# A hybrid attention and state-space decoder layer: feature tiles in halves on two PSUM banks, and the state-space stage, attention and late modulation tiles in a new order

## The diff under test

The order of the items changes, and with it the order of the weights, the banks and the places in memory. A feature tile is computed as two halves of 24 matmuls, each into one bank (banks 0 and 1 in turn), and each half is copied out by itself. Banks 2 and 3 now belong to the state-space stage, which moves between the key tiles and the first value tiles; its last matmuls (add) and the store of the states move from behind the output projection to there. Attention and the cached values stand between and behind the value tiles, and ada 12 to 23 come behind the third value tile, with their broadcast rows (mod 6 to 11) going through bank 7, which the turn and pv items use as well. Some buffers of the state-space stage move to other places in `arena`, `modbc` moves into it.

```diff
 MIDDLE = [
-    ("dt", 0), ("x", 0), ("ada", 8), ("ada", 9), ("x", 1), ("own", "q"), ("mod", 4), ("dt_sum", 0), ("ada", 10), ("turn_q", 0), ("dt_sum", 1),
-    ("x", 2), ("ada", 11), ("K", 0), ("dt_sum", 2), ("x", 3), ("mod", 5), ("turn_t", 0), ("ada", 12), ("K", 1), ("ada", 13), ("x", 4), ("mod", 6),
-    ("ada", 14), ("K", 2), ("x", 5), ("ada", 15), ("conv", 5), ("K", 3), ("own", "C"), ("mod", 7), ("ada", 16), ("K", 4), ("ada", 17),
-    ("own", "z"), ("turn_c", 0), ("mod", 8), ("ada", 18), ("k", 0), ("ada", 19), ("K", 5), ("k", 1), ("mod", 9), ("ada", 20),
-    ("ada", 21), ("K", 6), ("k", 2), ("mod", 10), ("ada", 22), ("ada", 23), ("K", 7), ("k", 3), ("mod", 11), ("new", 0),
-    ("exp", 0), ("v", 0), ("att", 0), ("pv", 0), ("exp", 1), ("v", 1), ("turn_v", 0), ("exp", 2), ("att", 1), ("pv", 1), ("exp", 3), ("exp", 4),
-    ("v", 2), ("att_w", 0), ("att_t", 0), ("turn_v", 1), ("att", 2), ("pv", 2), ("v", 3), ("pv", 3), ("att_w", 1), ("att_t", 1), ("turn_v", 2),
+    ("dt", 0), ("x", 0), ("ada", 8), ("ada", 9), ("x", 1), ("own", "q"), ("mod", 4), ("dt_sum", 0), ("turn_q", 0), ("dt_sum", 1),
+    ("x", 2), ("ada", 10), ("K", 0), ("dt_sum", 2), ("x", 3), ("ada", 11), ("turn_t", 0), ("K", 1), ("mod", 5), ("x", 4), ("K", 2),
+    ("x", 5), ("K", 3), ("conv", 5), ("own", "C"), ("K", 4), ("own", "z"), ("turn_c", 0), ("K", 5), ("k", 0), ("cfm", 0), ("tok", 0), ("z", 0),
+    ("k", 1), ("tok", 1), ("K", 6), ("tok", 2), ("k", 2), ("tok", 3), ("K", 7), ("tok", 4), ("prep", 0), ("k", 3), ("seg", 0), ("new", 0),
+    ("decay", 0), ("state", 0), ("exp", 0), ("v", 0), ("y", 0), ("exp", 1), ("exp", 2), ("gate", 0), ("exp", 3), ("exp", 4),
+    ("v", 1), ("add", 0), ("turn_v", 0), ("pv", 0), ("att", 0), ("squares", 0), ("ssd", 0), ("pv", 1), ("store", 0),
+    ("v", 2), ("att_w", 0), ("att_t", 0), ("turn_v", 1), ("att", 1), ("pv", 2), ("ada", 12), ("ada", 13), ("att_v", 0), ("pv", 3), ("mod", 6),
+    ("ada", 14), ("ada", 15), ("v", 3), ("att_w", 1), ("att_t", 1), ("att", 2), ("att_v", 1), ("mod", 7), ("pv", 4), ("ada", 16), ("ada", 17),
 ]
 
 MIXERS = [
-    ("tok", 0), ("tok", 1), ("att", 3), ("att_w", 2), ("pv", 4), ("tok", 2), ("tok", 3), ("turn_v", 3), ("tok", 4), ("att_w", 3), ("pv", 5), ("att_v", 0),
-    ("att_t", 2), ("z", 0), ("seg", 0), ("att_v", 1), ("att_t", 3), ("decay", 0), ("pv", 6), ("state", 0), ("turn_vs", 0), ("split", 0), ("split", 1),
-    ("att_v", 2), ("y", 0), ("pv", 7), ("att_v", 3), ("gate", 0), ("pv", 8), ("squares", 0), ("pv", 9), ("o", 0), ("ssd", 0), ("mix", 1), ("split", 2),
-    ("norm", 0), ("split", 3), ("out_s", 0), ("mix", 0), ("low", 3), ("gain", 0), ("out_s", 1), ("out_s", 2), ("out_s", 3),
+    ("turn_v", 2), ("att_w", 2), ("att_t", 2), ("mod", 8), ("pv", 5), ("ada", 18), ("ada", 19), ("att", 3), ("turn_v", 3), ("mod", 9), ("pv", 6),
+    ("ada", 20), ("ada", 21), ("att_v", 2), ("att_w", 3), ("att_t", 3), ("mod", 10), ("pv", 7), ("ada", 22), ("ada", 23), ("turn_vs", 0), ("split", 0),
+    ("att_v", 3), ("pv", 8), ("mod", 11), ("split", 1), ("pv", 9), ("o", 0), ("mix", 1), ("split", 2), ("norm", 0), ("out_s", 0), ("split", 3),
+    ("out_s", 1), ("out_s", 2), ("mix", 0), ("low", 3), ("gain", 0), ("out_s", 3),
 ]
...
-for item_ in [("ada", j) for j in EARLY] + MIDDLE + TAIL:
+for item_ in [("ada", j) for j in EARLY] + MIDDLE + MIXERS + TAIL:
...
-TURNS = [i for i in MIDDLE + MIXERS if i[0].startswith("turn") or i[0] == "pv" and i[1] <= GROUPS]
+TURNS = [i for i in MIDDLE + MIXERS if i[0].startswith("turn") or i[0] == "pv" and i[1] <= GROUPS or i[0] == "mod" and i[1] >= 6]
+TURNED = [i for i in TURNS if i[0] != "mod"]
 BY_POOL = [FIRST[i] for i in (("x", 0), ("out", 1), ("out", 2), ("up", 0), ("up", 1))]
 PROJ = [i for i in MIDDLE if i[0] in ("own", "x", "k", "v", "dt")]
...
+FILLS = [(i, h) for i in PROJ for h in range(1 if i[0] == "own" else 2)]
+HALVES = [(i, h) for i, h in FILLS if i[0] in ("x", "k", "v") and (i[1] % 2 == 0 or h == 0)]
...
+        xw, btk, xdt = at(A_XP, 4, SH * SP_), at(A_XP + 2048, 5, GR * NS), at(A_XP + 3328, SH * SP_)
+        lg, csd = at(A_MB + 1024, SH, OWN), at(A_MB + 1024, SH, OWN, parts=SH)
+        cbT, yo, yg = at(A_MB + 1600, GR, OWN), at(A_MB + 1744, SH * SP_), at(A_MB + 2256, SH * SP_)
+        xwo, state = at(A_MB + 2768, SH * SP_), at(A_MB + 3280, SH * SP_)
+        h0T = sb("h0T", [P, SH * SP_])
+        modbc = at(A_MB, 4, D, parts=OWN)
...
-        def computed(eng, item):
+        def bank_of(item, half):
+
+            return bk[FILLS.index((item, half)) % 2]
+
+        def emptied(item, half):
+
+            return S(f"proj_sb{FILLS.index((item, half)) % 2}")
+
+        def computed(eng, item, half):
 
             kind, n = item
             if kind == "dt":
                 eng.wait_ge(S("dt_ps"), 1)
-            elif kind in ("x", "k", "v") and n % 2 == 0:
-                eng.wait_ge(S("even_ps"), [i for i in MIDDLE if i[0] in ("x", "k", "v") and i[1] % 2 == 0].index(item) + 1)
+            elif (item, half) in HALVES:
+                eng.wait_ge(S("half_ps"), HALVES.index((item, half)) + 1)
             else:
                 used(eng, FIRST[item] + max(len(slots_of(item)) - 1, 0))
...
         def projected(eng, item):
 
-            i = PROJ.index(item)
-            eng.wait_ge(S(f"proj_sb{i % 2}"), i // 2 + 1)
+            for fill, (i, half) in enumerate(FILLS):
+                if i == item:
+                    eng.wait_ge(S(f"proj_sb{fill % 2}"), fill // 2 + 1)
...
+            def free_bank(item, half):
+
+                fill = FILLS.index((item, half))
+                if fill >= 2:
+                    pe.wait_ge(S(f"proj_sb{fill % 2}"), fill // 2)
+                return bk[fill % 2]
...
+            def feat_half(item, half, w, c0):
+
+                b = free_bank(item, half)
+                for f in range(KT):
+                    for k, (w_, x) in enumerate(three(w, (hh, hl))):
+                        ins = mm(b[:, 0:HF], w_[:, f, c0:c0 + P], x[:, f, half * HF:(half + 1) * HF],
+                                 start=f == 0 and k == 0, stop=f == KT - 1 and k == 2)
                 return ins
 
...
                     for i in range(len(slots_of(item))):
                         s = FIRST[item] + i
                         ins = token_tile(b0[0:m, i * IT:(i + 1) * IT], parts(pe, s), (hh, hl), m0, m, range(KT), True, True)
                         ins.then_inc(used_sem[PLACE[s]], 1)
                 elif kind in ("x", "k", "v"):
                     s = FIRST[item]
-                    ins = feat_tile(item, parts(pe, s), n % 2 * P, P)
-                    if n % 2 == 0:
-                        ins.then_inc(S("even_ps"), 1)
-                    else:
-                        ins.then_inc(used_sem[PLACE[s]], 1)
+                    w = parts(pe, s)
+                    for half in range(2):
+                        done = S("half_ps") if (item, half) in HALVES else used_sem[PLACE[s]]
+                        feat_half(item, half, w, n % 2 * P).then_inc(done, 1)
                 elif kind == "dt":
                     pe.wait_ge(S("wdt_low"), 1)
                     w = [x[:, :].rearrange("p (k c) -> p k c", k=KT) for x in (wdt_h, wdt_l)]
-                    feat_tile(item, w, 0, SH).then_inc(S("dt_ps"), 1)
...
 
                     pe.wait_ge(S("part_sb"), n + 1)
-                    if n > 4:
-                        pe.wait_ge(S("mod_sb"), n - 4)
-                    mm(bk[6][0:OWN, :], cst[:, K_KBC:K_KBC + OWN], part[:, :], start=True, stop=True).then_inc(S("mod_ps"), 1)
+                    if n == 5:
+                        pe.wait_ge(S("mod_sb"), 1)
+                    b = bk[6] if n < 6 else turn_bank(item)
+                    mm(b[0:OWN, :], cst[:, K_KBC:K_KBC + OWN], part[:, :], start=True, stop=True).then_inc(S("mod_ps"), 1)
...
                         ins.then_inc(S("turn_ps"), 1)
                     if n == 1:
 
-                        pe.wait_ge(S("mod_sb"), 8)
...
                     pe.wait_ge(S("rcomb"), n + 1)
                     if n:
                         pe.wait_ge(S("ptc"), n)
+                    else:
+                        pe.wait_ge(S("state_ready"), 2)
                     for t in range(4):
-                        ins = mm(bk[4][:, t * OWNP:(t + 1) * OWNP], att_p[:, n % 2, t * P:(t + 1) * P],
+                        ins = mm(bk[2][:, t * OWNP:(t + 1) * OWNP], att_p[:, n % 2, t * P:(t + 1) * P],
                                  rcomb[:, n % 2, :], start=True, stop=True)
                     ins.then_inc(S("att_t"), 1)
                 elif kind == "att_v":
 
-                    pe.wait_ge(S("b_tok"), 5)
+                    pe.wait_ge(S("state_ready"), 2)
                     pe.wait_ge(S("ptc"), n + 1)
                     turned(pe, ("turn_v", n))
                     for t in range(4):
...
                     t0, m = (n * P, min(P, PRE - n * P)) if n < 4 else (PRE, OWN)
                     if n == 0:
-                        pe.wait_ge(S("proj_sb0"), (len(PROJ) + 1) // 2)
```

(113 more changed lines are left out.)

80 lines of the change are left out of this document (33 added, 47 removed).

## The program it belongs to

```python
def _layer(x, mods, lw, attend, conv_prefix, h0, chunk, lam_init):
    ...
    sh1, sc1, ga1, sh2, sc2, ga2 = mods
    h = _rmsnorm(x, g_mix) * (1 + sc1) + sh1
    proj = h @ w_in
    q, k, v, z, xbc, dt_raw = jnp.split(proj, SPLITS, axis=-1)
    ...
    o = attend(q, k, v)
    att = _diff_combine(o, _diff_lambda(lq1, lk1, lq2, lk2, lam_init), subln_g, lam_init)
    xbc_act, conv_state = _causal_conv(xbc, conv_prefix, conv_w, conv_b)
    ssd, h_T = _ssd_branch(xbc_act, z, dt_raw, h0, dt_bias, a_log, d_skip, ssd_norm_g, chunk)
    mix = jnp.concatenate([att, ssd], axis=-1).astype(x.dtype) @ w_out
    x = x + ga1 * mix
    h2 = _rmsnorm(x, g_ffn) * (1 + sc2) + sh2
    u = jax.nn.relu(h2 @ w_up)
    x = x + ga2 * ((u * u) @ w_down)
    return x, k, v, conv_state, h_T.astype(x.dtype)
```

## The kernel as it stood

| | |
|---|---|
| time, median of 3 runs | 405.0 us (404.74, 405.0, 405.99) |
| span of the profiled execution, slowest core | 402.8 us (cores 393.9 to 402.8) |
| TensorE busy | 340.3 us, 85% |
| VectorE, ScalarE, GpSimd busy | 58%, 44%, 25% |
| DMA | 98.49 MB, mean 245 GB/s |
| chain that ended last | TensorE 67%, DMA 12%, VectorE 11%, issue 4%, ScalarE 2%, GpSimd 2% |

### Profiler output for the unedited kernel

The page is one execution under the profiler, slowest core; times in us unless marked ns, Lnnn a source line. Parts: engine busy times, 40 slices in busy tenths (PEclk is TensorE's granted clock), DMA queues, the critical chain, the costliest instruction groups (busy, mean ns, idle before and its releaser), DMA issues.

```text
span 402.8 us, 7495 instructions; the slowest of 8 cores (393.9 to 402.8 us)
## 1 busy us (share of the span) xinstructions
PE 340.3 (85%) x2830; PEld 275.4 (68%) x2830; DVE 234.1 (58%) x335; ACT 177.8 (44%) x239; POOL 102.5 (25%) x91
## 2 busy tenths in 40 slices
PE   1866599979996899999999499748529999999993
PEld 0732377777663587668888377538429999999992
DVE  2037666578676342216422612965869877877882
ACT  1413244425356334134432225050436888786651
POOL 1000575004354504532045433430811000000000
PEclk9996679989999599999999957967958999999998
DMA  7999998695988996897736951450843999999930
GB/s 186 327 336 338 317 325 211 202 306 183 308 309 269 310 336 236 255 342 228 275 107 181 282 179 55 156 210 0 264 154 114 329 309 317 334 337 338 346 142 29
DMA packets 18582, 98.49 MB, mean 245 GB/s; under 512 B 3735, under 2 KB 3996, under 8 KB 9076
## 3 DMA queue, kind: packets, MB, share of 16 engines
q1 hardware_dynamic: 12708, 79.98, 60.1%
q0 software_dynamic: 5840, 18.04, 15.4%
HBM read 96.87 MB, written 1.14 MB: 243 GB/s over the span
## 4 chain that ended last, share of the span: by engine, by line
PE 67%; DMA 12%; DVE 11%; issue 4%; ACT 2%; POOL 2%; SPq 1%; DVEq 0%; ACTq 0%; POOLq 0%
PE bank L535 27%; PE bank L527 11%; PE bank L528 10%; DMA ring<-in_weights 7%; PE bank L473 4%; DMA pages<-in_pages_k,idx 3%; DMA pages<-in_pages_v,idx 2%; POOL pages L439 2%; PE bank L645 2%; PE bank L477 2%; PE bank L556 2%; DVE arena L1381 1%; DVE ring_r L320 1%; PE bank L601 1%; DVE arena L1397 1%
## 5 line engine op out<-in xcount | busy, mean ns | idle before, releaser
L535 PE MATMUL bank<-high_r,arena_r 128*72 128x256 f32 (+1 forms) x352 | 68.8, 297 | 2.7 <-DVE arena_r L1127 2.6
L320 DVE TENSOR_TENSOR ring_r<-ring,high_r 128x2048 fp32r<-128x2048 f32 x21 | 52.1, 2488 | 26.1 <-ACT high_r L310 26.0
L535 PE MATMUL bank<-ring_r,arena_r 128*72 128x256 f32 (+1 forms) x224 | 65.5, 292 | 0.0
L527 PE MATMUL bank<-arena_r,high_r 128*128 128x260 f32 x224 | 60.6, 291 | 1.6 <-DVE ring_r L320 1.6
L310 ACT ACTIVATE high_r<-ring 128x2048 fp32r<-128x2048 f32 x24 | 45.7, 1910 | 34.1 <-DMA ring<-in_weights 25.5
L528 PE MATMUL bank<-arena_r,high_r 128*128 128x260 f32 x224 | 59.1, 286 | 0.0
L439 POOL DMA_INDIRECT pages<-in_pages_k,idx x32 | 38.0, 1188 | 69.3 <-PE bank L645 61.5
L535 PEld LDWEIGHTS bank<-high_r,arena_r 128*72 128x72 f32 (+1 forms) x352 | 48.8, 153 | 5.2 <-issue 5.2
L535 PE MATMUL bank<-pages_r,arena_r 128*72 128x256 f32 x288 | 51.6, 281 | 0.1
L527 PEld LDWEIGHTS bank<-arena_r,high_r 128*128 128x128 f32 x224 | 43.0, 192 | 7.7 <-issue 7.7
L439 POOL DMA_INDIRECT pages<-in_pages_v,idx x32 | 31.9, 996 | 57.2 <-PE bank L556 39.1
(11 more groups left out here) (253 smaller groups left out, 547.8 us busy)
## 6 DMA issues: line engine op xcount, KB each, us to landing
ring<-in_weights SPq DMA_DIRECT2D x56, 1024.0 KB, 13.7
arena<-in_weights SPq DMA_DIRECT2D x12, 1024.0 KB, 11.7
vtk<-in_weights SPq DMA_DIRECT2D x4, 1024.0 KB, 18.1
arena<-in_x_feat SPq DMA_DIRECT2D x2, 1040.0 KB, 9.4
arena<-in_gains SPq DMA_DIRECT2D x2, 288.0 KB
pages<-in_pages_k,idx POOLq DMA_INDIRECT x32, 9.1
pages<-in_pages_v,idx POOLq DMA_INDIRECT x32, 5.2
near<-bias_table POOLq DMA_DIRECT2D x2, 192.0 KB, 6.2
```

What stands on the lines that cost most here:

```text
L320: unit.tensor_tensor(slot_r(n), slot(n), high_of(s)[0], ALU.subtract).then_inc(lowered(n)[0], 1)
L527: mm(b0[0:m, 0:HF], w_[:, f, c0:c0 + m], x[:, f, 0:HF], start=st, stop=en)
L535: ins = mm(out, x_[:, f, m0:m0 + m], w_[:, j, :], start=start and j == 0 and k == 0, stop=stop and j == len(fs) - 1 and k == 2)
```

## A guess before measuring

The prediction took the kernel as bound by TensorE while feature tiles run and by waits afterwards. From 405.0 us it removed 16.6 and added 9.5, giving 397.9, stated as 398 us, range 388 to 407.

## Timing with the edit

Run time went up by 10.8%.

| | before | after |
|---|---|---|
| time, median of 4 runs each | 405.5 us | 449.91 us (448.05 to 453.51) |
| ratio to before | | 1.108 (1.103 to 1.113) |
| span of the profiled execution, slowest core | 402.8 us (core 6) | 448.6 us (core 5) |
| mean of 8 cores: span | 399.0 us | 441.5 us |
| of it TensorE idle | 61.6 us | 82.1 us |

The change makes the kernel 10.8% slower, about 44 us. In some executions one die (cores 0 to 3 or cores 4 to 7) is granted a lower clock and takes longer than the other: ratios leave these out, medians and mean spans hold all executions.

The account below looks back on a forecast made before the run.

Parts of the forecast that it names:

- No matmul is added; the change decides what stands beside the waits.: Whole kernel: the matmuls stay the same and only their place beside waits changes; 16.6 us removed, 9.5 us added.
- 8.4 us of lost clock: From 230 to 260 us, behind the last value tile: clocks of 0.50 and 0.83 lose 8.4 us, which the change removes.
- 4 us of idle time: From 260 to 270 us: of 5.45 idle us, 4 belong to the state-space norm and go; the attention norm's rest stays.
- the forecast gain: Behind the last value tile: 8.4 us of lower clock and 4 us of state-space norm idle time go.
- The 3 us of lower clock: Added beside the new waiting for key pages: some 3 us lost to a lower clock.
- The ada tiles as filler: At the wait for value pages: late ada tiles fill it, so its 4.2 us should go.
- 4.5 us of new waiting for key pages: Between key groups, where twelve ada tiles were filler: 4.5 us of new waiting on top of the 3.7 K loses.
- 2 us for the shared bank: Mod, turn and pv items sharing one bank: perhaps 2 us added.
- The way to the other side: Value pages meet twelve 1 MB ada tiles; eight groups each wait some 2 us, clock stays low: 410 us; slower 0.22.
- its own 16 us: Where value pages and late ada tiles meet: the gain is taken back and 16 us more of the sum, giving 410 us.
- the 397.9: Whole kernel: the predicted sum, 405.0 - 16.6 + 9.5 us, stated as 398 us.

## Afterwards

### Why the prediction was wrong

**The main cause.** The kernel took 449.9 us and not 398, because the feature tiles of the value stage (from the last key tile to the last value tile) had no idle time for the state-space and attention work to fill, and because that work brought its waits along. There TensorE was busy 33.25 of 33.3 us at full clock; with the change this stretch takes 68.2 us: 19.1 us more work at full clock, 6.5 us idle, 9.2 us lost to half clock. The place that the work left didn't get shorter, as ada tiles took it: 46.8 us became 57.6.

Experiments took the parts out one at a time. With two waits of 5.3 us removed from the new value stage (another bank for the state matmuls, one VectorE copy ahead of another) that stretch ran in 52.7 us, idle 0.4 us, at full clock throughout, and the kernel in 436.9: some 13 to 15 of the 44 us are these two waits and the clock that they cost, and the 19 us by which the stretch is still longer are the moved work. With ada 12 to 23 put back between the x and key tiles the kernel took 440.6 us, and the mean span of the cores 4 to 7 fell from 440.2 to 428.7 us, which puts some 12 us on their late place (9 by the medians of the time). The feature tiles in halves, alone in the kernel before, cost some 2 us of mean span.

**"No matmul is added; the change decides what stands beside the waits."** This is the step that failed. It holds for the count (2830 matmuls in either kernel) and fails for the price: the prediction wrote off 8.4 us of lost clock and 4 us of idle time where the work stood, and put nothing down where it went. With the ada tiles early, the stretch behind the last value tile did fall by 10.6 us (41.0 to 30.4 on core 0). That is near to the forecast gain by luck: 14.8 us of work at full clock left the stretch, its lost clock stayed (1.4 and 1.7 us), and its idle time rose from 7.3 to 11.3 us, as the work had stood beside waits that remain without it. The 8.4 us were also read on the slowest core; five of the eight cores lost only 1.4 to 1.5 us there.

The value stage grew by 27.5 us in the same run (33.4 to 60.9): 12.2 of work, 6.0 of idle time, 9.3 of clock. Moving work into a stretch that is 99.8% busy at full clock costs its whole time, and only what it frees elsewhere can pay for it.

**The 3 us of lower clock.** Mis-sized. The cores 4 to 7 lost 12.9 us more to a lower clock on average (25.6 to 38.5). On all eight it was 25.0, but the cores 0 to 3 were also granted 0.81 in long stretches of that execution. A wait between dense tiles isn't paid once: the state matmuls of the state-space stage waited 2.16 us for VectorE and then ran, 16 of them, in 8.05 us at half clock, 1.2 GHz, where they take 4.31 us at 2.4 GHz without the wait. The Trainium skill's page "TensorE: Matmul & The Clock Gate", section "HAM oscillation — how this bites in real kernels", describes the like for waits for a DMA: such a wait between groups of matmuls puts the array back to its lower clock, so that each group starts cold. The trace agrees for a wait for VectorE, with 8.05 us behind the wait and 4.31 without it.

**The ada tiles as filler.** The prediction let ada 12 to 23 fill the wait for value pages and charged nothing for their new place. That wait (4.2 us) did go. But they had filled before, too: between the first x tile and the first key tile, 11.8 us of full-clock work left and only 3.4 us of time, since TensorE then waits for VectorE, 5.4 us for the copy of a mod's part (the sums of an ada tile, on their way to its broadcast) and 4.6 us for the low half of a weight tile. And in the new place they cost more each. On core 5, L483 is an ada tile's matmuls and L487 its bias; first an early tile between two x tiles, from the chain of work that ended last (start us, us, what), then a late one from the timeline behind the last value tile:

```profile
71.27 0.97 PE bank L483 x16
72.24 0.52 PE bank L487 x2
...
```

```profile
270.31 1.93 PE L483 MATMUL bank<-ring,cT 128*2 128x256 f32 x16
272.17 1.01 PE L487 MATMUL bank<-bada,cst 8*2 8x256 f32 x2
```

A tile is 1.49 us at full clock and 2.94 at half. The whole stretch there ran at half clock (columns: us, busy us and instructions of TensorE, weight loads, VectorE, ScalarE, GpSimd, then granted clock, DMA share, GB/s):

```profile
257.40:286.00 28.60, 23.48 (x150) 10.03 (x154) 4.69 (x10) 3.58 (x7) 4.94 (x6) 0.50 0.88 306
```

Back between the x and key tiles, the twelve tiles lengthened the stretch from the first x tile to the last key tile by 20.1 us and shortened that from there to the last attention matmul by 26.3 (means of the cores 4 to 7): as filler they weren't free either, but dearer late than early. (8.6 of the 20.1 came ahead of the first key tile, where taking them out had given only 3.2 on the same cores.)

**4.5 us of new waiting for key pages.** Wrong in sign: with the change no core waits over 2.4 us for key pages, where the slowest core before waited 3.7.

**2 us for the shared bank.** Mis-sized: on core 5 the turned tiles wait 3.9 us in four places for ScalarE's copies out of bank 7, and 3.1 and 1.6 us are waits for VectorE's copies out of it, 8.6 us together. The 3.1 is one of the two waits above.

**The way to the other side** was said to be that value pages and twelve 1 MB ada tiles meet, at 410 us (its own 16 us on top of the 397.9 would give 414). The sign was that side's, the mechanism not: with an eighth of the bytes in those tiles the kernel took 449.6 us. What counts is where their matmuls stand, and not what they load. One load is seen on the chain that ended last, 10.3 us behind the last value tile, but with an eighth of the bytes that stretch was only 3.6 us shorter on the slowest core, and 1.8 on the mean of the cores 4 to 7.

**What stays open.** Whether the state-space matmuls cost more in the new place than in the old isn't settled: issued twice they added 6.2 us of mean span to the kernel before and 8.5 to the one after, but 6.4 and 3.1 on the cores 4 to 7 alone. With the two waits gone the kernel is still 7.2% slower, about 29 us; the windows of one core put 19 on the value stage (52.7 for 33.3) and 9 on the stretch behind it (56.1 for 46.8), and the key tiles give 8.6 back (37.7 to 29.1, mean of the cores 4 to 7). No run undid these one at a time, and none took away the two waits and the late ada tiles together. With the change, the start of the kernel, where the first x tile waits for a bank, and the stretch between attention and the MLP are each some 4 us longer on these cores; of these two only the first was tested, with the halves alone.

### What to carry to other kernels

Before moving work "into" a stage, read that stage's window: a stretch that is busy throughout at full clock has nothing to fill, and the moved work costs its full time there (19 us here) plus whatever its own chains make the engine wait. Don't book the idle time and lost clock of the old place as the gain: when work that stood beside waits leaves, the waits stay (here 14.8 us of work left a stretch and it got 10.6 us shorter, with more idle time than before). Price a wait of 2 to 3 us between dense tiles by the matmuls behind it as well (here 5.3 us of waits were worth 13 to 15), and look for waits that exist only through a shared bank or through the order in another engine's queue. Small independent tiles are worth most where they already fill waits; taking 11.8 us of them away gave back 3.4.

### What the runs showed of the hardware that was not expected

Half clock can go along with an engine that is mostly busy: from 257.4 to 286.0 us of the changed kernel's core 5 TensorE is busy 23.48 of 28.6 us and the granted clock is 0.50 throughout. A wait of 2.61 us stands ahead of the stretch, and none in it is longer than 1.81. Whether the waits or the kind of matmul hold it there was not separated.

A granted clock can stay between 0.5 and 1.0. In the profiled execution of the changed kernel each of the cores 0 to 3, one die, stood at 0.81 for over 100 us in all, cores 0 and 1 from 112 us on and cores 2 and 3 from 216 us on, and no core of the other die. Here are 20 us in which TensorE was busy without a gap, first on core 0, then on core 5 of the other die (columns as above):

```profile
150.00:160.00 10.00, 10.00 (x75) 8.77 (x74) 4.27 (x4) 3.83 (x7) 2.69 (x3) 0.81 0.40 117
160.00:170.00 10.00, 10.00 (x76) 8.70 (x75) 4.20 (x7) 4.21 (x7) 4.16 (x6) 0.81 0.45 138
```

```profile
150.00:160.00 10.00, 10.00 (x85) 9.89 (x84) 3.98 (x12) 6.38 (x13) 3.06 (x4) 1.00 0.50 170
160.00:170.00 10.00, 9.95 (x85) 8.90 (x84) 4.24 (x4) 2.55 (x7) 3.79 (x4) 1.00 0.55 185
```

Core 0 does 151 matmuls in the 20 us where core 5 does 170. It isn't what made the kernel slower: the slowest core is core 5, the median spans of the two dies are 442.8 and 442.1 us, and the same instructions with an eighth of the bytes in the late ada tiles, where the cores 0 to 3 stood at 0.81 for some 7 us, took 449.6 us. But it lengthens the mean span: 440.0 us on the cores 0 to 3 here, and 427.7 there.
